# Expert loop over sets of four experts, one home for the gathered rows, ring of six pieces

### What is the reference?

```python
h = rms_norm(x, norm_mix[0])
x = x + dilated_attention_mixer(h, attn_w_in[0], attn_q_norm[0], attn_k_norm[0], attn_w_out[0])
h = rms_norm(x, norm_ffn[0])
x = x + hierarchical_moe(h, ...)   # 64 experts, w_gate and w_up 1024x512, w_down 512x1024 each

# inside hierarchical_moe, for the rows xb that were routed to expert e
(jax.nn.silu(xb @ w_gate[e]) * (xb @ w_up[e])) @ w_down[e]
# each result row is multiplied by its gate and added to the row of its token
```

### What was edited?

The body of TensorE's loop becomes one set of four experts; the first two sets stay written out and the loop then makes 14 turns. The matmuls read `xT` always at buffer 0. VectorE stores the gathered rows of the next set in buffer 1 and, after its fourth part, copies them to buffer 0 in two halves; TensorE waits for each half (`xT_moved`) ahead of the chunks that need it. `pick_gated` and `spread` have one buffer; the four transposes that make `spread`, and ScalarE's copy of it, move from the second expert of a set to the fourth. In the loop the ring has six pieces in place of eight (the first eight experts keep their nine), and each load waits for the one six before it. The counterparts on SyncE run over sets of 12 loads.

```diff
+SET_LOADS = 3 * SET
+LOOP_AT = (8, 7, 0, 1, 2, 3)
+LOOP_RING = len(LOOP_AT)
...
-            def load_turn(first_expert, experts_before):
-
-                for n in range(LOADS):
-                    if n < RING:
-                        wait_used(LOADS - RING + n, experts_before - RING)
+            def load_set(first_expert, experts_before):
+
+                for n in range(SET_LOADS):
+                    if n < LOOP_RING:
+                        wait_used(SET_LOADS - LOOP_RING + n, experts_before - SET)
                     else:
-                        wait_used(n - RING, experts_before)
-                    load(n, first_expert)
+                        wait_used(n - LOOP_RING, experts_before)
+                    load_loop(n, first_expert)
...
-            with sp.Fori(2, EXPERTS // RING) as turn:
-                load_turn(turn * RING, turn * RING)
+            with sp.Fori(RING // SET + 1, EXPERTS // SET) as s:
+                load_set(s * SET, s * SET)
...
                         for k in range(CHUNKS):
+                            if what == e == 0 and k % 4 == 0 and not (first_turn and done == 0):
+                                pe.wait_ge(xT_moved, sets * 2 + (k // 4 - 1))
                             for j in range(FQ):
-                                last = mm(bank[2 + u % 2][SLOTS * j:SLOTS * (j + 1), what * P:(what + 1) * P],
-                                          xT[:, b, k, SLOTS * e:SLOTS * (e + 1)],
-                                          ring[:, piece_of(n, first_turn), k * FF + j * P:k * FF + (j + 1) * P],
+                                last = mm(bank[2 + e % 2][SLOTS * j:SLOTS * (j + 1), what * P:(what + 1) * P],
+                                          xT[:, 0, k, SLOTS * e:SLOTS * (e + 1)],
+                                          ring[:, piece_at(n), k * FF + j * P:k * FF + (j + 1) * P],
...
-                    if e == 1:
+                    if e == SET - 1:
                         pe.wait_ge(pickg_done, sets + 1)
                         pe.wait_ge(added, done * 2 + 4)
                         for t in range(TILES):
-                            last = tr(bank[5][:, t * P:(t + 1) * P], pick_gated[:, b, t, :], ident)
+                            last = tr(bank[5][:, t * P:(t + 1) * P], pick_gated[:, t, :], ident)
...
-            expert_pass(0, True)
-            with pe.Fori(1, passes) as it:
-                expert_pass(it, False)
+            for s in range(RING // SET):
+                set_pass(s, True)
+            with pe.Fori(RING // SET, passes * 2) as s:
+                set_pass(s, False)
...
-                    store_xT(e, 1 - b)
+                    store_xT(e)
+                    if e == SET - 1:
+                        dve.wait_ge(xT_done, done + (SET + 1))
+                        for half in range(2):
+                            chunks = slice(4 * half, 4 * half + 4)
+                            ve.tensor_copy(xT[:, 0, chunks, :], xT[:, 1, chunks, :]).then_inc(xT_moved, 1)
...
-                        pool.wait_ge(pick_done, sets + 3)
+                        pool.wait_ge(pick_done, sets + 2)
                         pool.wait_ge(spread_psum, sets + 1)
-                        gate_set(b, it * (2 * SET) + (AHEAD + b * SET))
+                        gate_set(1 - b, it * (2 * SET) + (b + 1) * SET)
```

More of the change, by code:

```diff
@@ L208, in trunk @@
         pick = region_k.rearrange("p (b t s) -> p b t s", b=16, t=TILES)[:, 8:10]
-        pick_gated = region_k.rearrange("p (b t s) -> p b t s", b=16, t=TILES)[:, 10:12]
-        spread = region_k.rearrange("p (b t s) -> p b t s", b=16, t=TILES)[:, 12:14]
+        pick_gated = region_k.rearrange("p (b t s) -> p b t s", b=16, t=TILES)[:, 10]
+        spread = region_k.rearrange("p (b t s) -> p b t s", b=16, t=TILES)[:, 12]
         hidden_gate = region_k[:, 14 * 512:14 * 512 + P]
@@ L302, in trunk @@
         ring_in = [sem(f"ring_in{s}") for s in range(RING)]
+        loop_in = [sem(f"loop_in{s}") for s in range(LOOP_RING)]
         tables_ready = sem("tables_ready")
@@ L357, in trunk @@
         xT_done = sem("xT_done")
+        xT_moved = sem("xT_moved")
         gate_psum = sem("gate_psum")
@@ L498, in wait_used, with load_loop @@
                 sp.wait_ge((gate_psum, up_psum, down_psum)[what], experts_before + (e + 1))
-            def load_turn(first_expert, experts_before):
-                for n in range(LOADS):
-                    if n < RING:
-                        wait_used(LOADS - RING + n, experts_before - RING)
-                    else:
-                        wait_used(n - RING, experts_before)
-                    load(n, first_expert)
+            def load_loop(n, first_expert):
+                sp.dma_start(ring[:, LOOP_AT[n % LOOP_RING], :], source(n, first_expert + matrix_of(n)[0])
+                             ).then_inc(loop_in[n % LOOP_RING], 16)
+            def load_set(first_expert, experts_before):
+                for n in range(SET_LOADS):
+                    if n < LOOP_RING:
+                        wait_used(SET_LOADS - LOOP_RING + n, experts_before - SET)
+                    else:
+                        wait_used(n - LOOP_RING, experts_before)
+                    load_loop(n, first_expert)
             sp.wait_ge(score_done, 2 * GROUP_UNITS)
@@ L528, in _ @@
                 load(n, 0, first_turn=True)
-            for n in range(LOADS):
-                if n < RING:
-                    wait_used(last_held(n), 0)
-                else:
-                    wait_used(n - RING, RING)
-                load(n, RING)
-            with sp.Fori(2, EXPERTS // RING) as turn:
-                load_turn(turn * RING, turn * RING)
+            for n in range(SET_LOADS):
+                if n < LOOP_RING:
+                    wait_used(last_held(LOOP_AT[n]), 0)
+                else:
+                    wait_used(n - LOOP_RING, RING)
+                load_loop(n, RING)
+            with sp.Fori(RING // SET + 1, EXPERTS // SET) as s:
+                load_set(s * SET, s * SET)
             sp.wait_ge(routing_done, 1)
@@ L541, in _ @@
                 with sp.Fori(1, rounds) as r:
-                    with sp.Fori(0, EXPERTS // RING) as turn:
-                        load_turn(turn * RING, r * EXPERTS + turn * RING)
+                    with sp.Fori(0, EXPERTS // SET) as s:
+                        load_set(s * SET, r * EXPERTS + s * SET)
             for t in range(TILES):
@@ L811, in combine @@
             def combine(t, half, b, to):
-                return mm(bank[to][:, :], spread[:, b, t, :], y_rows[:, b, half * 512:(half + 1) * 512],
+                return mm(bank[to][:, :], spread[:, t, :], y_rows[:, b, half * 512:(half + 1) * 512],
                           start=True, stop=True).then_inc(combine_psum, 1)
@@ L817, in _, with set_pass, piece_at @@
             pe.wait_ge(first_half_in, 3 * 16)
[L819 to L825, removed]
+            def set_pass(sets, first_turn):
+                other = (sets + 1) % 2
+                for e in range(SET):
+                    done = sets * SET + e
+                    n_gate, n_up, n_down = (LOAD_OF[sets * SET + e if first_turn else e, what] for what in range(3))
+                    def piece_at(n):
+                        return piece_of(n, True) if first_turn else LOOP_AT[n % LOOP_RING]
                     def wait_landed(n):
-                        piece = piece_of(n, first_turn)
-                        if piece == RING:
+                        if not first_turn:
+                            pe.wait_ge(loop_in[n % LOOP_RING], (sets - RING // SET) * (16 * SET_LOADS // LOOP_RING)
+                                       + 16 * (n // LOOP_RING + 1))
+                        elif piece_at(n) == RING:
                             pe.wait_ge(extra_in, 16)
-                        elif first_turn:
-                            pe.wait_ge(ring_in[piece], 16 * (earlier_fills(n) + 1))
-                        else:
-                            missing = 16 if piece == RING - 1 else 0
-                            pe.wait_ge(ring_in[piece], it * (16 * LOADS // RING) + (16 * (n // RING + 1) - missing))
+                        else:
+                            pe.wait_ge(ring_in[piece_at(n)], 16 * (earlier_fills(n) + 1))
                     if e == 0:
@@ L841, in expert_pass @@
                     for half in range(2):
-                        if e == 2 and half == 1:
-                            pe.wait_ge(spread_done, sets + 2)
                         pe.wait_ge(added, done * 2 + (half + 1))
-                        combine(e, half, 1 - b, to=COMBINE_BANK[half])
-                    if e == 0:
-                        pe.wait_ge(xT_done, done + SET)
+                        combine(e, half, other, to=COMBINE_BANK[half])
+                    if first_turn and done == 0:
+                        pe.wait_ge(xT_done, SET)
                     for what, n in enumerate((n_gate, n_up)):
@@ L874, in expert_pass @@
```

(28 more changed lines are left out.)

### Where does the old version spend its time?

How to read it: one execution, slowest core, us unless ns; L and a number is a source line. 1 busy time by engine, 2 the same in 40 slices (tenths; PEclk the granted TensorE clock), 3 DMA queues, 4 the chain that set the end, 5 groups by cost and what they waited for, 6 DMA issues and landing times.

```text
span 1235.1 us, 30106 instructions
## 1 busy us (share of the span) xinstructions
PE 985.8 (80%) x13378; PEld 710.8 (58%) x13378; DVE 371.7 (30%) x870; ACT 260.4 (21%) x630; POOL 93.9 (8%) x95
## 2 busy tenths in 40 slices
PE   8999999998997667677677777777777587668777
PEld 7777777776665545454454554554555455445454
DVE  5666446446222212121212121221222121212123
ACT  7445554454111101110111101111101110111010
POOL 0001443441000000000000000000000000000000
PEclk9999999998999998999989999998998998979898
DMA  8212124508999999999999999999999999999983
GB/s 305 103 69 68 70 77 196 205 13 322 427 426 426 427 426 426 426 426 426 427 426 425 426 428 425 425 426 428 425 426 426 427 425 426 426 427 425 425 379 157
DMA packets 36101, 428.82 MB, mean 347 GB/s; under 512 B 3968, under 2 KB 4096, under 8 KB 11008
## 3 DMA queue, kind: packets, MB, share of 16 engines
q1 hardware_dynamic: 35968, 426.73, 82.4%
HBM read 424.62 MB, written 2.10 MB: 345 GB/s over the span
## 4 chain that ended last, share of the span: by engine, by line
PE 46%; DMA 44%; issue 4%; DVE 3%; ACT 3%; SPq 0%; DVEq 0%
DMA ring<-w_down 41%; PE bank L853 8%; PE bank L874 6%; PE bank L812 6%; PE bank L807 6%; PE bank L560 4%; PE bank L562 4%; PE bank L561 4%; DMA ring<-w_up 2%; PE bank L639 1%; PE bank L652 1%; PE bank L668 1%; PE bank L715 1%; PE bank L777 1%; DVE slot_lo L1097 1%
## 5 line engine op out<-in xcount | busy, mean ns | idle before, releaser
L853 PE MATMUL bank<-ring,regions 128*32 128x128 f32 x8192 | 252.2, 277 | 67.5 <-DMA ring<-w_up 61.5
L853 PEld LDWEIGHTS bank<-ring,regions 128*32 128x32 f32 x8192 | 220.5, 111 | 134.3 <-DMA ring<-w_up 72.5
L874 PE MATMUL bank<-ring,regions 128*32 128x256 f32 x2048 | 163.4, 465 | 90.0 <-DMA ring<-w_down 70.5
L874 PEld LDWEIGHTS bank<-ring,regions 128*32 128x32 f32 x2048 | 80.0, 128 | 146.6 <-issue 101.5
L812 PE MATMUL bank<-regions 128*128 128x512 f32 x272 | 137.0, 630 | 28.3 <-issue 28.3
L807 PEld LDWEIGHTS bank<-regions 128*128 128x128 f32 x1024 | 129.3, 205 | 35.0 <-issue 35.0
L807 PE MATMUL bank<-regions 128*128 128x128 f32 x1024 | 141.5, 295 | 0.0
L1372 DVE COPY regions<-bank 32x256 f32<-32x256 f32 x128 | 54.3, 424 | 289.1 <-PE bank L874 288.3
L1070 ACT ACTIVATE regions<-bank 128x128 f32<-128x128 f32 x64 | 17.7, 277 | 540.9 <-PE bank L853 540.9
L1354 DVE TENSOR_TENSOR regions<-regions,bank 128x512 f32<-128x512 f32 x136 | 93.3, 687 | 70.5 <-PE bank L812 68.8
L1368 DVE TENSOR_TENSOR regions<-regions,bank 128x128 f32<-128x128 f32 x64 | 18.4, 287 | 290.8 <-ACT regions L1070 290.8
(11 more groups left out here) (147 smaller groups left out, 828.1 us busy)
## 6 DMA issues: line engine op xcount, KB each, us to landing
ring<-w_gate SPq DMA_DIRECT2D x64, 2048.0 KB, 37.1
ring<-w_up SPq DMA_DIRECT2D x63, 2048.0 KB, 36.6
ring<-w_down SPq DMA_DIRECT2D x62, 2048.0 KB, 35.3
ring<-w_pairs SPq DMA_DIRECT2D x24, 512.0 KB, 4.2
ring<-w_down SPq DMA_DIRECT2D x4, 1024.0 KB, 7.2
ring<-x_turned SPq DMA_DIRECT2D x8, 256.0 KB, 6.9
ring<-w_pairs SPq DMA_DIRECT2D x8, 256.0 KB, 7.0
regions<-x SPq DMA_DIRECT2D x4, 512.0 KB, 11.0
```

Of the source, the lines that this page charges most:

```text
L853: last = mm(bank[2 + u % 2][SLOTS * j:SLOTS * (j + 1), what * P:(what + 1) * P], xT[:, b, k, SLOTS * e:SLOTS * (e + 1)], ring[:, piece_of( ...
L874: last = mm(bank[6][SLOTS * q:SLOTS * (q + 1), 0:256], hiddenT[:, SLOTS * j:SLOTS * (j + 1)], ring[:, piece_of(n_down, first_turn), j * D ...
```

### How long did it take before?

| what | value |
|---|---|
| median time of 3 runs | 1236.61 us |
| time of the profiled execution | 1237.22 us |
| its span in the profile | 1235.1 us |
| TensorE matmul busy | 985.8 us (80%) |
| VectorE busy | 371.7 us (30%) |
| ScalarE busy | 260.4 us (21%) |
| GpSimd busy | 93.9 us (8%) |
| mean DMA rate over the span | 347 GB/s |
| chain that ended last | PE 46%, DMA 44%, issue 4%, DVE 3%, ACT 3% |
| of it, loads of `w_down` into the ring | 41% |

### What was predicted before the run?

The prediction took the transfer of the expert weights at 426 GB/s as the bound. Nothing removed or added lay on that path, so the sum was 0, with up to 0.5 us at the end: 1236.8 us, between 1234.0 and 1240.5.

### Faster or slower?

New time over old: 0.9849, so faster.

The kernel takes 1217.71 us (median of 4 runs, 1214.9 to 1219.19), against 1236.11 us before (median of 4 runs, 1233.68 to 1238.57). The ratio is 0.9849, with a 95% interval of 0.983 to 0.9868: 18.4 us, or 1.5%, faster. The prediction said no change.

The account below looks back on a forecast made before the run.

Parts of the forecast that it names:

- the DMA engines are busy all the time at 426 GB/s, so the bytes of the weights set the time and nothing that the change removes lies on the path: In the expert stage, weight transfer bounds the kernel: 59 us a set of four experts; nothing removed or added on the path.
- The loop returns 13 times, and each return costs TensorE 4.8 us: At TensorE's loop end: 13 returns instead of 6, each 4.8 us without instructions.
- Pauses at each return cost nothing, as a set has time to spare: In TensorE's loop, a set with its return takes 50.4 us, under the 59 us of its weights; no cost.
- Six ring pieces keep the DMA engines fed, and the latency of a load falls to about 27 us: In the weight ring, some 5.5 loads stay queued; latency falls from 37.1 us, enough if TensorE lags under about 25 us.
- The two copies of xT, up to 0.7 us each, fall in the gap of a return, and the spread step only moves: On VectorE, the copies hide within the 4.8 us return gap; moving the spread step adds nothing to the path.
- The way to slower: Longer loop returns or TensorE longer at low clock push a set over 59 us: about 1250 us; slower has chance 0.14.

### Why was the prediction wrong?

The prediction said 1236.8 us, no change, with 1234.0 to 1240.5 as its range; measured were 1217.71 us.

- **The main cause.** TensorE's loop body of eight experts did not stay in its instruction memory and was fetched by DMA in each turn, the body of four was not: 121 packets of instructions before, 31 after. A load of weights is complete only when all 16 DMA engines have reported, and the 90 packets of 16 KB held back only eight of these reports. In the kernel before, the slow eight were 21.6 us behind on the last load, in the kernel after 3.6 us: 18.0 us. With nothing but the body of eight experts put back the kernel took 1235.2 us. With GpSimd's otherwise idle loop lengthened by 600 waits a set, so that it fetched 46 more packets of 8 KB, and TensorE left alone, the last load landed 24.9 us later than in the kernel after and the kernel took 1254.0 us, 9.7 us of it the end of GpSimd's own loop. With 300 waits a set, a body that is not fetched again, it took 1218.4 us.
- **The step that failed: the DMA engines are busy all the time at 426 GB/s, so the bytes of the weights set the time and nothing that the change removes lies on the path.** The share of 1.01 was true, but some of this work was not weights, and it was not shared evenly. The page's row of instruction packets, 1.98 MB and 0.7% of the engines' time, was left out of the sum. Taken at the mean rate it would still have misled: 1.47 MB at 428 GB/s is 3.4 us. On eight engines alone the same bytes are 6.9 us, and by the time that the trace records for a packet (1.07 us, 90 packets) 12.0 us. Measured were 18.0 us, 1.6 us for each of the about 11 packets that an engine got; what the rest consists of stays open. The drop to half rate ahead of the end stood in the trace of before (0.51 and 215 GB/s at 1204 to 1212 us).
- **The loop returns 13 times, and each return costs TensorE 4.8 us: wrong.** The pause was taken to be the price of a return; it was the price of a body that had to be fetched. With four experts the combine follows the gather at once. The Trainium skill, page Runtime: NRT & Kernel Launch, section Instruction fetch mechanics, gives TensorE's instruction RAM as 128 KiB, or 2048 instructions. A set has 4 x 182 matmuls and as many weight loads (the 11648 matmuls of the expert loop, divided by 64 experts), 1456 instructions and some waits, two sets 2912. The runs agree: the first stays, the second is fetched.
- **Pauses at each return cost nothing, as a set has time to spare: right, though they did not come.** With 4.5 us of useless products at the start of each of the 14 sets the kernel took 1216.3 us.
- **Six ring pieces keep the DMA engines fed, and the latency of a load falls to about 27 us: right.** It fell to 25.0 to 27.3 us (35.3 to 37.1 us before), and with the ring of six alone in the kernel before the time was 1236.7 us.
- **The two copies of xT, up to 0.7 us each, fall in the gap of a return, and the spread step only moves: right in effect.** The two copies take 0.76 us together, and TensorE goes from the combine to the gate products without a pause, though the gap they were to fall in is gone.
- **The way to slower was named, the way to faster was not.** The risk named was a longer return of the shorter body. That a shorter body may need no fetch was not considered.

### What carries over to other kernels?

In a kernel with a loop, read the page's instruction queues: packets that keep coming with the turns say that the body does not stay in the engine's instruction memory, and halving it can end them. A load waits for the slowest of its DMA engines, so a mean share of 1.0 and a flat mean rate don't show that the bytes are the bound; look whether the rate ends in a step at half or less, and at how far the 16 reports of a load lie apart. A little traffic that always lands on the same engines is priced per engine and not against the mean rate, even when it belongs to an engine that is otherwise idle. And where a test lengthens a loop, take its effect on the stream from where the last load lands: the total can hold the end of the lengthened loop itself, as 9.7 of 36.3 us here.

### What did the runs show of the hardware?

- A fetch packet of 16 KB put its DMA engine back by 1.6 us (18.0 us x 8 engines / 90 packets), one of 8 KB by 0.66 us (15.2 us in 23 packets, with 600 waits a set on GpSimd). A packet of 16 KB of weights takes an engine 0.61 us at the stage's rate (428 / 16 = 26.8 GB/s), so instructions cost 2.6 and 2.1 times their bytes.
- TensorE's fetches, in packets of 16 KB through queue 8, put eight of the 16 reports back (from 3.6 to 21.6 us behind the first). GpSimd's, in packets of 8 KB through queue 14, put back one (to 20.8 us with 600 waits a set).
- GpSimd's body of about 620 instructions was fetched in each turn and that of about 320 was not (57 and 13 packets in its queue, 11 in the kernel after). The Trainium skill, page Runtime: NRT & Kernel Launch, section Instruction fetch mechanics, gives 32 KiB, 512 instructions, for the engines other than TensorE, and these two runs lie on either side of it. The exact limit was not tried, on either engine.
- Why the lag grew by more than the bytes explain was not settled, nor why GpSimd's fetches hit one engine and TensorE's eight, nor why even without fetches eight engines report about 2 us after the others.
